# Attention mixers of a ten-stage block: scores of two heads in turns, wider value products, finer side steps, norms on GpSimd

### What is the reference?

```python
for l in range(2):
    h = rms_norm(x, attn_norm[l])
    fq, fk, fv, ff, dq, dk, dv, sq, sk, sv, iq, ik, iw = split(h @ w_in[l])     # 2762 columns
    # fox: 6 heads of 64, q and k normed, forget gates: q.k/8 + c[t] - c[s], causal softmax, times fv
    # diff: 4 heads, two maps of 32 each, q and k normed and rotated, (softmax1 - lam*softmax2) @ dv, normed
    # dsa: 6 heads of 64, one shared k and v; an indexer (4 heads) keeps the top 128 causal keys of a query
    x = x + concat(o_fox, o_diff, o_dsa) @ w_out[l]
    gate, up = split(rms_norm(x, ffn_norm[l]) @ w_gate_up[l])
    x = x + (silu(gate) * up) @ w_down[l]
```

### Which lines change?

Scores of fox and dsa units are issued for two heads at once (`beside=2`): the first product of one head, then that of the other, and so on; the two heads' operands lie on rows 0 to 63 and 64 to 127. Value products of the mixers take 128 columns of values into 128 columns of the output bank, except for the last heads of a group; the right 64 columns are overwritten by the next head. Fox units start only after the last projection piece. The generators are advanced 16 times per piece by one step, where it was 8 times by two; the attention moves half a step each time. A block's transposes are followed by one more empty step, and parts wait four steps more. The multiply by the inverse norm is done by POOL and no longer by DVE. In the tail the banks for scores, transposes and outputs are 4, 2 and 1, where they were 3, 2 and 2.

```diff
     def advance(self, k=1):
-        for line in list(self.beside):
-            g, name, pace = line
-            for _ in range(k * pace):
-                if next(g, 0) is None:
-                    continue
-                self.beside.remove(line)
-                self.ended.add(name)
-                break
+        for _ in range(k):
+            for line in list(self.beside):
+                g, name, pace, _ = line
+                line[3] += pace
+                while line[3] >= 1:
+                    line[3] -= 1
+                    if next(g, 0) is None:
+                        continue
+                    self.beside.remove(line)
+                    self.ended.add(name)
+                    break
...
-            feed(q, M, y, kg if fine else 1)
+            feed(q, M, y, 2 * kg if fine else 1)
...
-            if fine and (y == 0 and m * kg % 4 == 0 if ends else m == 0):
+            if fine and i % 2 == 0:
                 q.advance()
...
+def scores_pe(q, M, n, units, xs, rs):
+
+    passes = [[] for _ in range(4)]
+    for x in xs:
+        u = units[x]
+        b, old = M.take(("at_s", n, x), rs.next(), ("at_m", n, x))
+        wide = max((u["i"] + 1) * P, 256)
+        (qh, ql), (kh, kl) = u["q"], u["k"](wide)
+        for step in u["ready"]:
+            q.wait_ge(*step)
+        if old:
+            q.wait_ge(*old)
+        flat = M.banks[b][:, 0:wide]
+        blocks = flat.rearrange("p (a b) -> p a b", b=P)
+        if u["add"]:
+            left, right, step = u["add"]
+            q.wait_ge(*step)
+            passes[0].append((flat, left, right[:, 0:wide]))
+        for y, (left, right) in enumerate(((qh, kh), (ql, kh), (qh, kl))):
+            passes[1 + y].append((blocks if len(right.shape) == 3 else flat, left, right))
+    begin = 0 if passes[0] else 1
+    for y in range(begin, 4):
+        for x, (out, left, right) in zip(xs, passes[y]):
+            mm = q.e.matmul(out, left, right, start=(y == begin), stop=(y == 3))
+            if y == 3:
+                mm.then_inc(*q.up("at_s", n, x))
...
+            if u["slot"] % u["beside"] == 0:
+                scores_pe(q, M, n, units, range(x, x + u["beside"]), rs)
...
+            o0, wide = u["slot"] * 64, u["wide"]
             for kb in range(u["i"] + 1):
-                mm = q.e.matmul(M.banks[o][:, u["slot"] * 64:u["slot"] * 64 + 64],
-                                tb[y % len(tb)][:, kb * P:(kb + 1) * P], u["values"](kb),
+                mm = q.e.matmul(M.banks[o][:, o0:o0 + wide],
+                                tb[y % len(tb)][:, kb * P:(kb + 1) * P], u["values"](kb, wide),
                                 start=(kb == 0), stop=(kb == u["i"]))
...
-                f.append(dict(i=i, group=4 + g, slot=h, chosen=None, needs=[("gates", n), ("fq", n), ("fk", n)], then=None,
+                f.append(dict(i=i, group=4 + g, slot=h, chosen=None, needs=[("product", n), ("gates", n), ("fq", n), ("fk", n)], then=None, beside=2, wide=128 if h < 5 else 64,
...
     for c in range(4):
         yield
         v, h = X.PJ[:, c, off:off + nh * dh].rearrange("p (h d) -> p h d", d=dh), 0
-        q.wait_ge("pt", n, name, "norm", c)
+        q.wait_ge("pt", n, name, "rec")
+        q.e.tensor_tensor(v, v, X.NS[:, c, o:o + nh].unsqueeze(2).broadcast_to((P, nh, dh)),
+                          ALU.mult).then_inc(*q.up("pt_n", n, name, c))
+        q.wait_ge("pt_n", n, name, c)
...
-            q.along(g, name, n, pace=2)
+            q.along(g, name, n)
         if c0 == Q_DV:
-            q.along(at_pe(q, M, n, X.units(M, n), X.bufs, rs, rt, ro), "attention", n, pace=1)
-    rs.items, rt.items, ro.items = [4, 0, 1], [5, 2], [6, 3]
+            q.along(at_pe(q, M, n, X.units(M, n), X.bufs, rs, rt, ro), "attention", n, pace=0.5)
+    rs.items, rt.items, ro.items = [4, 0, 1, 2], [5, 3], [6]
+    q.ended.add(("product", n))
     q.finish("attention", n)
```

More of the change, by code:

```diff
@@ L81, in along @@
     def along(self, g, *name, pace=1):
-        self.beside.append((g, name, pace))
+        self.beside.append([g, name, pace, 0])
     def advance(self, k=1):
-        for line in list(self.beside):
-            g, name, pace = line
-            for _ in range(k * pace):
-                if next(g, 0) is None:
-                    continue
-                self.beside.remove(line)
-                self.ended.add(name)
-                break
+        for _ in range(k):
[9 more added lines that the diff above has]
+                    break
     def finish(self, *name):
@@ L337, in pe_rows @@
         ends = held[-1] + kg == nk
-        for m, (k, y, t) in [(m, z) for m in range(4) for z in ks] if ends else [(m, z) for z in ks for m in range(4)]:
+        turns = [(m, z) for m in range(4) for z in ks] if ends else [(m, z) for z in ks for m in range(4)]
+        for i, (m, (k, y, t)) in enumerate(turns):
             b, old = bs[m]
-            if fine and (y == 0 and m * kg % 4 == 0 if ends else m == 0):
+            if fine and i % 2 == 0:
                 q.advance()
@@ L701, in at_pe @@
             u = units[x]
-            W = (u["i"] + 1) * P
             if u["slot"] == 0:
                 u["ob"] = M.take(("at_o", n, u["group"]), ro.next(), ("at_done", n, u["group"]))
[L705 to L722, removed]
+            if u["slot"] % u["beside"] == 0:
+                scores_pe(q, M, n, units, range(x, x + u["beside"]), rs)
         if y3 is not None:
@@ L872, in units @@
                 r0 = 64 * (h % 2)
-                out.append(dict(i=i, group=i, slot=h, needs=(), then=None, add=None, chosen=None,
+                out.append(dict(i=i, group=i, slot=h, needs=(), beside=1, wide=64, then=None, add=None, chosen=None,
                                 q=[x[r0:r0 + 64, h // 2, i * P:(i + 1) * P] for x in self.QA],
@@ L878, in units @@
                                 vready=[("va_a", n, 2), ("va_d", n, 3)],
-                                values=lambda kb, h=h: self.VA[:, kb, h * 64:(h + 1) * 64],
+                                values=lambda kb, w, h=h: self.VA[:, kb, h * 64:h * 64 + w],
                                 done=done if h == 7 else None))
@@ L1762 @@
 COLUMN_OF = {"s": Q_SQ, "d": Q_DQ, "fq": Q_FQ, "fk": Q_FK}
+MORE = 4
 SQUARES = {"d": 0, "fq": 1, "fk": 0, "s": 1}
@@ L1855, in units @@
                 rr = 32 * (x % 4)
-                d.append(dict(i=i, group=g, slot=x, chosen=None, add=None, needs=[("d", n)],
+                d.append(dict(i=i, group=g, slot=x, chosen=None, add=None, needs=[("d", n)], beside=1, wide=128 if x < 6 else 64,
                               q=self.q3(DQ + x // 4, rr, 32, i), k=self.k3(DK + x // 4, rr, 32), mask=caus, times=None,
                               ready=[("t_lo", n, DQ + x // 4), ("t_lo", n, DK + x // 4)], vready=[("pj", n, Q_DV, 3)],
-                              values=lambda kb, x=x: self.PJ[:, kb, Q_DV + (x // 2) * 64:Q_DV + (x // 2) * 64 + 64],
+                              values=lambda kb, w, x=x: self.PJ[:, kb, Q_DV + (x // 2) * 64:Q_DV + (x // 2) * 64 + w],
                               done=done_d if x == 7 else None,
@@ L1870, in units @@
                               ready=[("t_lo", n, FQ + h // 2), ("t_lo", n, FK + h // 2)], vready=[("pj", n, Q_FV, 3)],
-                              values=lambda kb, h=h: self.PJ[:, kb, Q_FV + h * 64:Q_FV + h * 64 + 64],
+                              values=lambda kb, w, h=h: self.PJ[:, kb, Q_FV + h * 64:Q_FV + h * 64 + w],
                               done=done_f if h == 5 else None))
-                s.append(dict(i=i, group=8 + g, slot=h, add=None, needs=[("s", n), ("chosen", n)], then=None,
+                s.append(dict(i=i, group=8 + g, slot=h, add=None, needs=[("s", n), ("chosen", n)], then=None, beside=2, wide=128 if h < 5 else 64,
                               q=self.q3(SQ + h // 2, rr, 64, i), k=self.k3(SK, rr, 64), times=None,
@@ L1876, in units @@
                               ready=[("t_lo", n, SQ + h // 2), ("t_lo", n, SK)], vready=[("pj", n, Q_SQ, 3)],
-                              values=lambda kb: self.PJ[:, kb, Q_SV:Q_SV + 64], done=done_s if h == 5 else None))
+                              values=lambda kb, w: self.PJ[:, kb, Q_SV:Q_SV + w], done=done_s if h == 5 else None))
         return d + f + s
@@ L1943, in turns_pe @@
             yield
+            yield
 def turns_act(q, M, X, n, blocks):
@@ L1989, in part_act @@
     yield
-    for c in range(4):
+    for c in range(4 + MORE):
         yield
@@ L2056, in part_pe @@
     off, nh, dh, o, ws, roped, blocks = PARTS[name]
-    for _ in range(11):
+    for _ in range(11 + MORE):
         yield
@@ L2161, in index_dve @@
         e.tensor_tensor(acc, acc, b3(M.kc(K_CAUS + 512 - W, W)), ALU.add).then_inc(*q.up("ix", n, i))
-    q.along(best_dve(q, M, X, n), "chosen", n, pace=2)
+    q.along(best_dve(q, M, X, n), "chosen", n)
 def best_dve(q, M, X, n):
@@ L2198, in index_act @@
             yield
-    q.along(idle(96), "chosen", n, pace=2)
+    q.along(idle(96), "chosen", n)
```

(10 more changed lines are left out.)

### What did one profiled run look like?

How to read it: one execution, slowest core, us unless ns; L and a number is a source line. 1 busy time by engine, 2 the same in 40 slices (tenths; PEclk the granted TensorE clock), 3 DMA queues, 4 the chain that set the end, 5 groups by cost and what they waited for, 6 DMA issues and landing times.

```text
span 4228.5 us, 44035 instructions
## 1 busy us (share of the span) xinstructions
PE 3904.3 (92%) x18016; PEld 3231.1 (76%) x18016; DVE 1731.3 (41%) x3058; ACT 1361.7 (32%) x2286; POOL 247.8 (6%) x220
## 2 busy tenths in 40 slices
PE   7998998889989998997889987989999978899999
PEld 6887877778878887886778876768788767687887
DVE  3333545443233325537343235643333256524332
ACT  3223433232232224433232233432322234323221
POOL 0000012100000000018000000000000000000000
PEclk9999999999999999998999999955999999659999
DMA  4332310123323322320223321100233221002332
GB/s 132 95 100 82 85 40 1 48 82 95 99 80 99 96 96 77 90 67 1 71 84 96 99 68 52 54 1 8 83 100 95 78 58 48 11 1 80 97 97 85
DMA packets 235977, 299.24 MB, mean 71 GB/s; under 512 B 10240, under 2 KB 180352, under 8 KB 235776
## 3 DMA queue, kind: packets, MB, share of 16 engines
q1 hardware_dynamic: 235632, 295.71, 23.0%
q10 hardware_dynamic: 144, 0.72, 0.1%
HBM read 294.29 MB, written 2.10 MB: 70 GB/s over the span
## 4 chain that ended last, share of the span: by engine, by line
PE 84%; DVE 8%; ACT 4%; issue 2%; POOL 1%; DMA 0%; SPq 0%; ACTq 0%; DVEq 0%; POOLq 0%
PE ps L313 13%; PE ps L314 13%; PE ps L315 13%; PE ps L348 10%; PE ps L349 10%; PE ps L350 10%; PE ps L743 3%; PE ps L730 2%; PE ps L719 2%; PE ps L995 2%; ACT f_AR L412 1%; PE ps L721 1%; PE ps L720 1%; DVE f_AR L2178 1%; POOL f_H L498 1%
## 5 line engine op out<-in xcount | busy, mean ns | idle before, releaser
L269 DVE TENSOR_TENSOR r_WS<-f_W,r_WS 128x1024 fp32r<-128x1024 f32 (+2 forms) x561 | 675.9, 1206 | 1596.2 <-ACT r_WS L260 1595.0
L260 ACT CAST r_WS<-f_W 128x1024 fp32r<-128x1024 f32 (+2 forms) x561 | 575.9, 1028 | 1564.1 <-PE ps L315 807.1
L313 PE MATMUL ps<-r_X,r_WS 128*128 128x512 f32 x2464 | 965.7, 392 | 5.9 <-DVE r_WS L269 5.2
L315 PE MATMUL ps<-r_X,r_WS 128*128 128x512 f32 x2464 | 961.1, 390 | 0.0
L314 PE MATMUL ps<-r_X,r_WS 128*128 128x512 f32 x2464 | 961.0, 390 | 0.0
L313 PEld LDWEIGHTS ps<-r_X,r_WS 128*128 128x128 f32 x2464 | 464.0, 188 | 102.7 <-DVE r_WS L269 5.5
L348 PE MATMUL ps<-r_WS,r_AR 128*128 128x512 f32 x1376 | 536.2, 390 | 2.9 <-DVE r_AR L2328 1.3
L315 PEld LDWEIGHTS ps<-r_X,r_WS 128*128 128x128 f32 x2464 | 463.5, 188 | 96.7
L314 PEld LDWEIGHTS ps<-r_X,r_WS 128*128 128x128 f32 x2464 | 464.3, 188 | 94.8
L349 PE MATMUL ps<-r_WS,r_AR 128*128 128x512 f32 x1376 | 535.9, 389 | 0.0
L350 PE MATMUL ps<-r_WS,r_AR 128*128 128x512 f32 x1376 | 535.9, 389 | 0.0
(11 more groups left out here) (318 smaller groups left out, 3892.2 us busy)
## 6 DMA issues: line engine op xcount, KB each, us to landing
f_W<-in_ffn_w_gate SPq DMA_DIRECT2D x88, 512.0 KB, 3.8
f_W<-in_ffn_w_up SPq DMA_DIRECT2D x88, 512.0 KB, 3.7
f_W<-in_ffn_w_down SPq DMA_DIRECT2D x88, 512.0 KB, 3.5
f_W<-in_w_gate_up SPq DMA_DIRECT2D x88, 512.0 KB, 3.5
f_W<-in_w_down SPq DMA_DIRECT2D x44, 512.0 KB, 3.8
f_W<-in_odd_w_in SPq DMA_DIRECT2D x40, 512.0 KB, 3.7
f_W<-in_even_w_in SPq DMA_DIRECT2D x24, 512.0 KB, 3.7
f_W<-in_w_in SPq DMA_DIRECT2D x20, 512.0 KB, 3.6
```

The source lines that it names most:

```text
L260: q.e.copy(M.split_of(t)[0], M.raw_of(t)).then_inc(*q.up("w_hi", t))
L269: q.e.tensor_tensor(l, M.raw_of(t), h.bitcast(F32), ALU.subtract).then_inc(*q.up("w_lo", t))
L313: q.e.matmul(bank, wh[:, k - k0, js], x[0][:, k, :], start=(k == 0), stop=False)
L315: mm = q.e.matmul(bank, wl[:, k - k0, js], x[0][:, k, :], start=False, stop=(k == nk - 1))
```

### How long did it take before?

| | |
|---|---|
| profiled execution's own time | 4230.44 us |
| span of its trace | 4228.5 us |
| mean granted clock of TensorE | 0.916 |
| PE busy | 3904.3 us (92%) |
| PE weight loads busy | 3231.1 us (76%) |
| DVE busy | 1731.3 us (41%) |
| ACT busy | 1361.7 us (32%) |
| POOL busy | 247.8 us (6%) |
| chain that ended last | PE 84%, DVE 8%, ACT 4% |

### Did it help?

Faster: a run takes 4.8% less time than it did.

The changed kernel takes 4027.9 us (median of 4, 4025.81 to 4028.34) against 4231.26 us on the same chip: a ratio of 0.9519, 95% interval 0.9502 to 0.9535, or 203 us less. The mean granted clock went from 0.916 to 0.951, PE's busy time from 3904.3 to 3745.7 us. The two mixers hold it all: the first one's out projection begins its transposes at 2843 us, where it was 2944, and at the second one's, 3600 against 3801, the lead is twice as large.

A forecast was written before the change was run, and what follows sets the result against it. The prediction took PE at 1.2 GHz to bound the tail behind each mixer's projection. From 4230.8 us its terms gave 4159 without a clock rise and 4024 with it; with some tail still slow it forecast 4055, range 3990 to 4165.

The forecast's parts named there:

- large term: Tail after the last projection piece, both mixers: denser PE work brings full clock, 135 us less; most of it at 60 in 100.
- The overlap of the row halves: Scores of the mixers: two heads in turns on different row halves overlap, up to 31 us less per mixer, 62 in all.
- a cost of 20 us: Value products twice as wide: an estimated 10 us more per mixer at the low clock, 20 in all.
- half of 40.9 us of waits ahead of the transposes: Ahead of the tail: finer side steps, one more behind each transpose and norms off DVE save 40 us over two mixers.
- the 10 of later fox heads: Behind the product: a few more heads run there since the forget heads wait for it, 10 us more.
- 312 us of tail: PE-bound time at half speed after the last projection piece: 152 us in the first mixer and 160 in the second.
- The strongest case for slower: Clock stays 0.50, halves don't overlap, wider products cost 20 us a mixer, POOL norms with one bank add waits: 4250 us.

### Why was the prediction right?

**The main cause is TensorE's clock in the fox and dsa part behind the projection.** Before, PE was busy there for 150 us out of 150 in the first mixer, at a granted clock of 0.50, which is 1.2 GHz. After, the same 543 instructions take 80 us at 0.95, nearly all at 2.4 GHz. With the two pieces of the change that touch PE's work there undone (scores of one head after the other, value products 64 columns wide) and all else kept, the stretch took 150 us at 0.50 again and the kernel 4166 us for 4028: 138 of the 203 us. This is the step that the prediction named as its large term: the two heads in turns and the wider products would take the fox and dsa part to full clock.

**Either piece raises the clock, and the two overlap.** From 4166 us, wide values alone gave 4063 (103 us), pairs of scores alone 4050 (116 us), both 4028 (138 us). With pairs alone the clock rose behind the first pairs, then stayed at 0.50 for some 33 us and rose again. With wide values alone it stayed at 0.50 for 26 us, to 7 us behind the start of the first head with four wide products in a row, and was at 1.00 from then on in that mixer. Together the clock rose within some 4 us of the first pair and mostly stayed. The kernel before with nothing but the wide values took 4124 us, 108 less.

**Idle time doesn't explain why the clock stays low, but falls came behind it.** PE had no idle time in the 150 us at 0.50, so what it does while busy decides whether the clock rises. The scores' transposes were the same in every run. Once up, the clock fell where PE waits for ACT behind the scores of 384 columns: a wait of 2.55 us in the first mixer and 2.72 in the second of the changed kernel, 2.33 and 2.82 with pairs and narrow values. With single heads and wide values it fell in the second mixer, where the wait was 0.83 us, and not in the first, where it was 0.40. It was back after 3 to 10 us with wide values and after some 33 us with narrow ones, in both mixers. So the wide values also bring the clock back. Which property of the denser work raises it, the runs don't tell.

The Trainium skill, "TensorE: Matmul & The Clock Gate", section "What's actually happening", says that the slow clock is the default and activity releases it. The trace agrees, and adds that a PE which reads 100% busy can be left at 1.2 GHz for 150 us. The Trainium skill, on the same page, section "Loop structure matters more than you think", advises to keep matmuls back to back so that the clock stays. By the two together the tail would have been fast before, since PE had no gap in 150 us, and it wasn't, so the measurement decides.

**The overlap of the row halves was foreseen; its share of the time was smaller.** Two heads of 512 keys at 1.2 GHz took 2.71 us in turns, and twice 2.28 one after the other. At full clock two heads of 384 keys took 1.25 us in turns, and twice 1.07 one after the other. The Trainium skill, "TensorEngine Tiling (Array Packing)", section "Key Properties", says that different tiles can load weights and multiply in parallel; the trace agrees. Added to the kernel with wide values, the pairs brought 35 us (4063 to 4028), and in these is the clock's earlier rise. The prediction had 62 us, counted at the low clock. At the high one a pair saves less, and part of that goes into waits: PE was idle for 9 of 80 us with pairs, for under 1 of 98 with single heads.

**The wide value products were counted as a cost of 20 us and cost nothing.** Four of them, eight instructions, take 1.57 us at 1.2 GHz at 64 columns and at 128, and 0.81 us at full clock at either width. The prediction took a cost from the doubled columns; the row it rested on (357 ns mean at 64 columns) doesn't say what bounds the instruction, and the mean fell to 297 ns once the clock rose.

**The projection part gained more than was said, and for other reasons.** The prediction took half of 40.9 us of waits ahead of the transposes per mixer, 40 us in all. The waits went from 40.9 to 12.7 us, the projection part became 33 us shorter in the first mixer, and all of the change but pairs and wide values is worth 65 us. Not all of the 33 us is waiting saved: 49 more PE instructions now run in the stretch behind the projection (146 for 97). Of the 65, the grain of the side steps is 21 us (with the same steps taken in pairs the kernel took 4049 us) and the norms on POOL are 9 (4037 us with them on DVE; there the fox heads began 3 us later and the clock came up 4 us later). The remaining 35 us lie with the empty steps around the transposes, the later start of fox and the banks; they weren't separated, and adding the two parts assumes that they don't overlap.

**The sum landed for the right reason, and so close by luck.** 4024 us was the sum with full clock in the whole tail and 4055 us the forecast with part of it slow; 4028 us came. Taken in the order of the runs, the clock and what comes with it gave 103 us for 135, the pairs on top 35 for 62, the wide products cost nothing for 20, and all the rest gave 65 for 30 (40 less the 10 of later fox heads). The differences cancel to some 5 us. The prediction also counted 312 us of tail, the second one from a window of 160 us that begins 15 us ahead of the first fox head; the two tails were 150 and 151 us. That the out projection gets full clock at once holds to within some 5 us: 0.65 in its first 5 us of the first mixer, 0.50 in those of the second, and 1.00 and 0.93 in the next 5. One slow part stayed outside the sum: the 42 us behind the projection, with the last diff heads (32-row scores), are at 0.60 after the change, as the 39 us were at 0.56 before it.

**The strongest case for slower didn't come.** It had the clock stay at 0.50, no overlap and the single output bank as a new wait. The wait is there: value products wait 10.2 us per mixer for DVE, 4.94 us of it in one piece at 2728 us, and none at all in the kernel before with wide values, which has two output banks and the high clock as well. The number of banks was not changed alone, so that the bank is the cause is likely and not shown.

### What carries over to other kernels?

If a stretch reads PE busy at 100% while its granted clock is 0.50, its instructions are priced at half speed, and making PE's work denser can bring more than taking work away. Try widening the moving side of narrow fp32 products first, even into columns that are overwritten or thrown away: here, from 64 to 128 columns, it cost no time and alone brought 108 us (22 us where the pairs were already in). Look at the waits too: behind one of 2.55 us the clock fell here. Then put products that use 64 rows in turns on the two halves, and read the granted clock in windows of 20 us, since a mean hides where it falls back.

### What did the runs show that was not expected?

- fp32 products of 64 and of 128 columns take the same time: four (eight instructions) take 1.57 us at 1.2 GHz and 0.81 us at 2.4 GHz.
- PE stayed at 1.2 GHz for 150 us in two kernels while busy all the time, with 64-column value products, single transposes and 64-row scores of up to 512 columns.
- Behind the same wait for ACT (2.55 and 2.33 us in the first mixer) the clock was low for some 3 us with wide value products and for some 33 us with narrow ones.
- A shift of 3 us in when the pairs begin moved the rise of the clock: with the norms on DVE the 15 us from 2768 on had a mean clock of 0.79 for 1.00, and the kernel took 9 us more.
